# The order of scores, turned weights and values in the attention of a two-block network

**Profile.** How to read it: one execution, slowest core, us unless ns; L and a number is a source line. 1 busy time by engine, 2 the same in 40 slices (tenths; PEclk the granted TensorE clock), 3 DMA queues, 4 the chain that set the end, 5 groups by cost and what they waited for, 6 DMA issues and landing times.

```text
span 3064.8 us, 36911 instructions
## 1 busy us (share of the span) xinstructions
PE 2952.6 (96%) x15064; PEld 2380.5 (78%) x15064; DVE 1486.4 (48%) x2227; ACT 1018.0 (33%) x1667; POOL 287.4 (9%) x379
## 2 busy tenths in 40 slices
PE   7999999999899999999999999998988999999998
PEld 4877788777788888878877778886766688878886
DVE  5657342316755554265555633337555544443333
ACT  3232222213521221255554422224374433332222
POOL 0210010102310000015330200001000000000000
PEclk9999999999999999999999999999999999999999
DMA  6324222111243443112211244322222133323332
GB/s 245 106 66 148 76 65 58 35 31 57 94 136 122 131 124 110 58 47 71 53 52 45 79 128 138 97 89 77 78 69 62 58 87 98 107 86 96 97 97 75
DMA packets 82234, 271.99 MB, mean 89 GB/s; under 512 B 11407, under 2 KB 14777, under 8 KB 81408
## 3 DMA queue, kind: packets, MB, share of 16 engines
q1 hardware_dynamic: 72432, 243.30, 26.2%
q0 software_dynamic: 7280, 16.68, 1.9%
q10 hardware_dynamic: 2352, 9.63, 0.8%
HBM read 267.36 MB, written 8.95 MB: 90 GB/s over the span
## 4 chain that ended last, share of the span: by engine, by line
PE 86%; DVE 6%; ACT 5%; DMA 2%; issue 1%; POOL 0%; DVEq 0%; ACTq 0%
PE bank L645 25%; PE bank L646 24%; PE bank L648 21%; PE bank L650 3%; PE bank L850 3%; PE bank L938 2%; PE bank L928 1%; PE bank L824 1%; PE bank L825 1%; DMA row_w<-in_ada_rows 1%; DVE small L2130 1%; DVE w_lo L1688 1%; PE bank L956 1%; PE bank L675 1%; ACT w_hi L1134 1%
## 5 line engine op out<-in xcount | busy, mean ns | idle before, releaser
L645 PE MATMUL bank<-x_lat_hi,w_hi 128*128 128x512 f32 x2064 | 837.1, 406 | 9.5 <-DVE w_lo L1688 5.7
L646 PE MATMUL bank<-x_lat_lo,w_hi 128*128 128x512 f32 x2064 | 808.4, 392 | 0.0
L1688 DVE TENSOR_TENSOR w_lo<-w_raw,w_hi 128x1024 fp32r<-128x1024 f32 (+3 forms) x410 | 473.3, 1155 | 598.7 <-ACT w_hi L1134 597.8
L648 PE MATMUL bank<-x_lat_hi,w_lo 128*128 128x512 f32 x1802 | 705.6, 392 | 0.0
L1134 ACT ACTIVATE w_hi<-w_raw 128x1024 fp32r<-128x1024 f32 (+3 forms) x410 | 400.7, 978 | 430.7 <-PE bank L650 370.6
L645 PEld LDWEIGHTS bank<-x_lat_hi,w_hi 128*128 128x128 f32 x2064 | 389.7, 189 | 119.2 <-issue 38.4
L646 PEld LDWEIGHTS bank<-x_lat_lo,w_hi 128*128 128x128 f32 x2064 | 390.2, 189 | 76.6 <-issue 4.8
L648 PEld LDWEIGHTS bank<-x_lat_hi,w_lo 128*128 128x128 f32 x1802 | 339.9, 189 | 73.5
L645 PE MATMUL bank<-x_ctx_hi,w_hi 128*128 128x256 f32 x896 | 267.9, 299 | 5.2 <-DVE x_ctx_lo L1760 3.2
L646 PE MATMUL bank<-x_ctx_lo,w_hi 128*128 128x256 f32 x896 | 255.2, 285 | 0.0
L648 PE MATMUL bank<-x_ctx_hi,w_lo 128*128 128x256 f32 x780 | 222.2, 285 | 0.0
(11 more groups left out here) (402 smaller groups left out, 4009.4 us busy)
## 6 DMA issues: line engine op xcount, KB each, us to landing
w_raw<-in_w SPq DMA_DIRECT2D x180, 512.0 KB, 3.6
w_raw<-in_ada SPq DMA_DIRECT2D x84, 512.0 KB, 4.3
w_raw<-in_in SPq DMA_DIRECT2D x62, 512.0 KB, 3.6
w_raw<-in_ret_in SPq DMA_DIRECT2D x48, 512.0 KB, 3.6
w_raw<-in_na_qkv SPq DMA_DIRECT2D x24, 512.0 KB, 3.7
w_raw<-in_w SPq DMA_DIRECT2D x24, 384.0 KB, 3.0
w_raw<-in_ret_out SPq DMA_DIRECT2D x32, 256.0 KB, 2.6
row_w<-in_ada_rows ACTq DMA_DIRECT2D x6, 1024.0 KB, 19.4
```

What stands on the lines that cost most here:

```text
L645: matmul(o, hi, x[0][:, k, :], start=k == 0, stop=False)
L646: matmul(o, hi, x[1][:, k, :], start=False, stop=False)
L648: matmul(o, lo, x[0][:, k, :], start=False, stop=False)
L1688: tensor_tensor(w_lo[:, slot, 0:n], w_raw[:, i % NRAW, 0:n], w_hi[:, slot, 0:n].bitcast(F32), ALU.subtract).then_inc(s["w_used"], 1)
```

**Timings so far.**

| what | value |
|---|---|
| median of 3 runs | 3061.47 us |
| profiled execution | 3066.08 us, span 3064.8 us |
| TensorE matmuls busy | 2952.6 us, 96% |
| VectorE busy | 1486.4 us, 48% |
| ScalarE busy | 1018.0 us, 33% |
| granted TensorE clock, mean | 0.986 |
| 1400 to 1600 us (`na` in linear blocks) | TensorE busy 200.0 of 200 us |
| 2100 to 2200 us (`dil`) | TensorE busy 91.4 us, granted clock 0.94 |
| 2200 to 2300 us (`dil`, recurrence) | TensorE busy 90.4 us, granted clock 0.97 |
| 2300 to 2400 us (`dil`, then `moba`) | TensorE busy 89.0 us, granted clock 0.97 |
| 2400 to 2500 us (`moba`) | TensorE busy 98.5 us, granted clock 1.00 |

**Reference program.**

```
s = q @ k^T (+ bias)             # float32
p = exp(s - max(s)) / sum(exp)   # softmax over the keys
o = p @ v                        # heads of 64 channels
y = o_of_all_heads @ w_out
```

**Modification.** Before, TensorE's order for the units 0 to 3 is S0, V, S1, T0, A0, S2, T1, A1, S3, T2, A2, T3, A3 (S scores, V the transposes of the values, T turned weights, A values). After, it is S0, V, S1, T0, S2, A0, T1, S3, A1, T2, A2, T3, A3. The number of ticks is the same. On ScalarE `o_hi` of a unit moves from the start of the next period to behind the turned copies of the next unit, and so behind the exponentials that are issued with those copies. On VectorE `weights_of` moves from the end of a period to the start of the next one, ahead of the next unit's bias, and `o_lo` of a unit moves from after the next but one unit's bias to the start of the period after that one.

```diff
--- before.py
+++ after.py
@@ -901,7 +901,7 @@
 
 
         def attend(name, units, scores_of, v_ready, v_tiles=None):
-            for t in range(len(units) + 1):
+            for t in range(len(units) + 2):
                 if t < len(units):
                     scores_of(units[t])
                     yield
@@ -909,7 +909,10 @@
                     if v_tiles:
                         v_tiles()
                     yield
-                else:
+                if t > 1:
+                    values(name, units[t - 2], v_ready)
+                    yield
+                if 0 < t <= len(units):
                     u = units[t - 1]
                     T.wait_ge(s[f"{name}_weighted"], u.n + 1)
                     count = TURNS[name] * u.n
@@ -918,8 +921,6 @@
                             count += 1
                             turn(name, u, bank, e0, first, heads, nt, count)
                         yield
-                    values(name, u, v_ready)
-                    yield
 
         def turn(name, u, bank, e0, first, heads, nt, count):
             free(bank, (s[f"{name}_turned_copied"], count))
@@ -1413,31 +1414,31 @@
 
 
         def attend(name, units, ctx_copies=None):
-            for t in range(len(units) + 1):
+            for t in range(len(units) + 2):
                 if t < len(units):
                     if ctx_copies:
                         ctx_copies(units[t])
-                    if t > 1:
-                        o_hi(name, units[t - 2])
                     yield
-                else:
-                    o_hi(name, units[t - 2])
                 if t == 0:
                     exponentials(name, units[0])
                     yield
-                else:
+                if t > 1:
+                    if t > len(units):
+                        o_hi(name, units[t - 2])
+                    yield
+                if 0 < t <= len(units):
                     u = units[t - 1]
                     count = TURNS[name] * u.n
-                    for i, step in enumerate(turns(name, u)):
+                    steps = turns(name, u)
+                    for i, step in enumerate(steps):
                         for bank, e0, first, heads, nt in step:
                             count += 1
                             turned_copy(name, u, bank, e0, first, heads, nt, count)
                         if i == 0 and t < len(units):
                             exponentials(name, units[t])
+                        if i == len(steps) - 1 and t > 1:
+                            o_hi(name, units[t - 2])
                         yield
-                    if t == len(units):
-                        o_hi(name, u)
-                    yield
 
         def exponentials(name, u):
             A.wait_ge(s[f"{name}_max"], u.n + 1)
@@ -2123,29 +2124,27 @@
 
 
         def attend(name, units, add_bias, v_copies=None):
-            for t in range(len(units) + 1):
+            for t in range(len(units) + 2):
+                if t > 2:
+                    o_lo(name, units[t - 3])
+                if 0 < t <= len(units):
+                    weights_of(name, units[t - 1])
                 if t < len(units):
                     u = units[t]
                     add_bias(u)
                     nc.vector.tensor_reduce(u.neg, u.p, AX, ALU.max, negate=True).then_inc(s[f"{name}_max"], 1)
-                    if t > 1:
-                        o_lo(name, units[t - 2])
                     yield
-                else:
-                    o_lo(name, units[t - 2])
                 if t == 0:
                     if v_copies:
                         v_copies()
-                    weights_of(name, units[0])
                     yield
-                else:
+                if t > 1:
+                    if t > len(units):
+                        o_lo(name, units[t - 2])
+                    yield
+                if 0 < t <= len(units):
                     for _ in turns(name, units[t - 1]):
                         yield
-                    if t < len(units):
-                        weights_of(name, units[t])
-                    else:
-                        o_lo(name, units[t - 1])
-                    yield
 
         def weights_of(name, u):
             V.wait_ge(s[f"{name}_exp"], 2 * u.n + 2)
```

**Effect.** Run time went up by 0.51%.

The changed kernel takes 3076.7 us (median of 4 runs, 3073.16 to 3080.86) against 3061.51 us for the kernel before in the same comparison (median of 4 runs, 3061.26 to 3063.67). The ratio is 1.0051, 95% interval 1.0038 to 1.0064: 15 us slower.

The account below looks back on a forecast made before the run. TensorE was taken to bound the kernel, with only its waits inside attention able to move. Terms of 10 + 3 + 2 - 2 gave 13 us at most, taken as 10 us: 3071.5 us, range 3062 to 3083 us.

Parts of the forecast that it names:

- The mechanism and the place: Block attention: the third unit's values, at a new block's first tick, wait for the low part behind the weight split.
- The size in the block attention: Block attention: next turn moves from 2383.6 to about 2386.1 us, 2.5 us a pair, 10 us for four pairs.
- One wait: Block attention, third unit's values: start at about 2383.1 us, 3.9 us late; the next turn 2.5 us late.
- What the other mixers cost: Two dilated pairs lose about 1.5 us each; eight neighbourhood pairs 0.1 to 0.3 us each, 2 us in all.
- What the new order wins: Dilated attention: the copy's wait of 1.20 us moves from values to scores; 2 us won at other places of that kind.
- The sum: Whole kernel: 10 + 3 + 2 - 2 = 13 us lost at most; 10 us taken.
- a part hidden by later waits: Whole kernel: waits that follow hide part of the 13 us at most, so 10 us is taken.
- The rival: Earlier scores let VectorE and ScalarE run ahead, most of 8.6 us goes: about 3055 us; faster by over 0.2% 0.08.

**Why the prediction was right, and which of its terms were off.**

**Main cause.** The change makes the kernel 15 us slower (3061.5 to 3076.7 us) because the result of one unit (128 queries of a pair of heads) is read out of its PSUM bank, bank 3, later than the next unit's product with the values wants to be written there. The result is read twice. ScalarE takes its high part, now only after the next exponentials, and VectorE its low part, now one period later and in the block attention behind the split of a new weight block. TensorE's values then waited 18.5 us for low parts; before it was 0.4 us. With both parts taken in the slot of the values, and the new order of TensorE kept, the kernel took 3057.8 us against 3065.1 us for the kernel before in that comparison, a ratio of 0.9977 (0.9968 to 0.9987). The late reads cost 22.7 us and the new order on TensorE gives 7 us back.

**The mechanism and the place: right.** The prediction said that the third unit's values in the block attention would have to wait for the low part behind the weight split. They waited 3.17 us in the first two pairs of heads. Taking the low part one slot earlier, and nothing else, brought that to 0.53 us and the ratio from 1.0051 to 1.0013.

**The size in the block attention: too small.** It was put at 2.5 us a pair, 10 us. The four pairs lost 1.6, 4.5, 1.5 and 6.2 us, 13.8 us, and with the change in the block attention alone the ratio was 1.0054, all of the loss. The term was off in both directions:

- One wait was priced too high. The prediction had the values 3.9 us late and the next turn (transposes of the softmax weights) 2.5 us late. Counted from the first scores of the pair they were 3.0 us late (18.89 to 21.91 us) and 1.6 us late (23.29 to 24.90 us). It took the end of the exponentials as fixed, but with the scores a slot earlier they came 0.84 us earlier in the pair. The clock times that it gave (2383.1 and 2386.1 us) agree with the trace (2383.21 and 2386.20 us) only because the changed kernel had reached this pair 1.0 us later.
- The pairs are not alike. The third pair's wait was 1.72 us. The last pair, whose attention runs between the products that merge the mixers, had three waits (0.38, 1.92 and 2.08 us) and not one.
- A wait of 3 us was priced as 3 us, while in the second pair the granted clock fell to 0.50 of full speed, the lower of its two levels (1.2 of 2.4 GHz), for a slice of 4 us behind it. Of the 14.8 us between the two spans, 6.1 are matmuls that took longer.

**How much of it is the clock.** The fall in the second pair came after slices in which TensorE was busy 2.95 and 1.88 of 4 us, and the clock was back within 8 us. The Trainium skill (TensorE: Matmul & The Clock Gate, section "What's actually happening") says that the clock is held back unless TensorE is active; the trace agrees in the second pair. The same wait of 3.17 us in the first pair, with slices busy 3.05 and 1.79 of 4 us, brought no fall. In the profile of the kernel with the block attention alone changed, both of these waits brought one. So the clock is a cost that one execution has and another has not: the four runs of the changed kernel were 3073.2 and 3074.3 us at a mean clock of 0.987 and 0.986, and 3079.1 and 3080.9 us at 0.983. It does not replace the waits as the cause. In executions with one and the same mean clock, 0.984, the kernel before took 3065.7 to 3068.0 us, that with the block attention alone changed 3078.4 to 3080.7 us, and that with the parts read in time 3060.3 and 3062.3 us.

**What the other mixers cost: too large.** The prediction had 3 us lost in the dilated attention and 2 us in the neighbourhood attention, less 2 us won. The waits for low parts were there: 1.3 and 2.8 us in the two dilated pairs, and 2.0 us in the neighbourhood attention, all of it at the end of the last pair and none in the seven before. But the gain was larger than thought and they cancel: the change in the block attention alone gave 1.0054 (1.0039 to 1.0069), the whole change 1.0051 (1.0038 to 1.0064).

**What the new order wins: most of it missed.** It was put at 2 us and is 7 us. The prediction said that the 8.6 us for which the dilated values wait for the copy of the turned softmax weights would go over to the scores, which write to the same banks. Waits of 1.42 and 1.20 us did so unchanged. But two of 2.0 and 2.7 us became 1.23 and 1.21 us, and two of 0.65 us went: in the kernel with the parts read in time 3.8 us are left before the scores and 1.2 us before the values, so 3.6 us are gone. Another 1.4 us went before the transposes of the values and 1.2 us before turns of the block attention. In all, TensorE was idle for 103.7 us of the span in place of 112.2 us, 8.5 us less.

**The sum, and where it was lucky.** The terms came to 13 us, and 3 us were taken off for a part hidden by later waits. No run shows such a part. The block attention was put 3.8 us too low and the rest, net, 2 to 4 us too high (2.0 by the spans of the two profiles, 3.9 by the two ratios), so the sum owes its nearness to the 15 us in part to errors that cancel.

**The rival.** The kernel coming out near 3055 us, since TensorE's new order wins most of the waits with bank 3 freed in time, was the strongest way to the other side. A kernel that frees bank 3 in time exists, at 3057.8 us (3065.1 us before), but it is another one: it needs the two reads of bank 3 in the slot of the values. It won 3.6 of the 8.6 us, not most of them.

**What to carry to other kernels.**

When a product is moved later in the order of one engine, the reads that free its output do not have to move with it. The read-out of a PSUM bank is 0.3 us of work on an engine that is half idle, and held TensorE up for 3 us because of what stood ahead of it in that engine's order: the exponentials on ScalarE, and on VectorE a 1.2 us split whose own input was not there yet. VectorE idled for 3.71 us with the read queued behind it. List, for each write into a bank, the point at which the bank is read and what lies ahead of that read in its engine's queue, a new weight block above all. And where two late places lie on one chain, try them one by one and together: here each was worth 10 to 13 us, and half of the mend would have left the kernel slower than it was.

**What the runs showed of the hardware.**

A single pause of 3.17 us of TensorE, behind stretches at full clock, was followed in one place by a slice of 4 us at a granted clock of 0.50 and in another place of the same execution by none. So pairs of heads with the same work and the same wait lost 1.6 us (the first, clock 1.00) and 4.5 us (the second, clock 0.90 in the mean). Two more such pauses, in the kernel with the block attention alone changed, were both followed by a lower clock, in slices of 4 us at 0.54 and 0.70.
